# Layout of the bf16 expert copies in DRAM: three runs of 128 rows by 2048 numbers instead of one run of 128 rows by 6144

## The diff under test

`wb` gets the shape of `moe_w`. The cast then reads and writes whole blocks in the same order; the load from `wb` takes three rows of 2048 numbers for each partition, from three places, instead of one row of 6144. Which experts are copied, when, and on which queues is unchanged.

```diff
-    wb_d = nc.dram_tensor("wb", [2, NE, 128, 6144], BF16, kind="Internal").ap()
+    wb_d = nc.dram_tensor("wb", [2, NE, 3, 128, 2048], BF16, kind="Internal").ap()
...
             def cast(l, ex):
                 if cast_w.busy():
                     pool.wait_ge(*cast_w.busy())
-                pool(pool.queue.dma_start(out=pieces(wb_d[l, ex], 3), in_=rows_of(wmoe_d[l, ex]))).then_inc(*cast_w.next(l, ex))
+                pool(pool.queue.dma_start(out=wb_d[l, ex], in_=wmoe_d[l, ex])).then_inc(*cast_w.next(l, ex))
...
                 if ex in CAST[l]:
                     s, v = wslot(l, ex)
                     sp.wait_ge(*cast_w.at(l, ex))
-                    sp(sp.queue.dma_start(out=v, in_=wb_d[l, ex])).then_inc(*ld_wb[s].next(l, ex))
+                    sp(sp.queue.dma_start(out=pieces(v, 3), in_=rows_of(wb_d[l, ex]))).then_inc(*ld_wb[s].next(l, ex))
```

## The program it belongs to

```python
combine = (group_onehot[:, :, None] * inner[:, None, :]).astype(h.dtype)  # (T,NG,EPG)
y = jnp.zeros_like(t)
for g in range(N_EXPERT_GROUPS):                          # 4 groups of 8 experts
    gu = jnp.einsum('td,edf->tef', t, w_gate_up[g])       # w_gate_up[e]: 1024 x 512
    gate, up = jnp.split(gu, 2, axis=-1)
    act = jax.nn.silu(gate) * up * combine[:, g, :, None]
    y = y + jnp.einsum('tef,efd->td', act, w_down[g])     # w_down[e]: 256 x 1024
...
for i in range(DEPTH):                                    # DEPTH = 2
    ...
    x = layer_norm(DEEPNORM_ALPHA * x + (1 + gt_m) * y, ...)
    h = x * (1 + sc_f) + sh_f
    y = hierarchical_moe(h, ...)
    x = layer_norm(DEEPNORM_ALPHA * x + (1 + gt_f) * y, ...)
```

## The kernel as it stood

| what | value |
|---|---|
| median of 3 runs | 1853.23 us (1840.19 to 1890.97) |
| profiled execution, its own time | 1838.26 us |
| its span on the slowest core (core 3) | 1835.6 us |
| spans of the 8 cores | 1809.5 to 1835.6 us |
| granted TensorE clock of the 8 cores | 0.868 to 0.875 |
| PE busy | 1315.8 us (72%) |
| DVE busy | 1208.4 us (66%) |
| DMA, moved over the span | 343.88 MB, mean 187 GB/s |
| chain that ended last, by engine | DMA 34%, PE 31%, DVE 25% |

### Profiler output for the unedited kernel

One profiled execution on the slowest core, in us unless ns is written; L12 is line 12 of the kernel. 1 busy time (PEld: TensorE's weight loads), 2 busy tenths in 40 slices (PEclk: granted clock), 3 DMA queues, 4 the chain that ended last, 5 costly groups with the idle time before them and its releaser, 6 DMA issues.

```text
span 1835.6 us, 26752 instructions; the slowest of 8 cores (1809.5 to 1835.6 us)
## 1 busy us (share of the span) xinstructions
PE 1315.8 (72%) x9847; PEld 795.0 (43%) x9847; DVE 1208.4 (66%) x2619; ACT 701.3 (38%) x1419; POOL 450.5 (25%) x579
## 2 busy tenths in 40 slices
PE   1479778786737766767069998899995476778766
PEld 1245445443425545544034554444452354556522
DVE  2155467886768645675277877688777676678658
ACT  1456566653522222221133454435342222223245
POOL 3131111001034435342201111011101353455222
PEclk9889899988858879788579999899998687889888
DMA  9979999967979899987997999999998579999787
GB/s 159 192 130 179 87 133 136 153 129 110 115 131 194 231 234 236 194 216 218 211 208 132 169 152 156 170 167 153 154 146 176 185 192 299 291 278 259 236 261 320
DMA packets 110835, 343.88 MB, mean 187 GB/s; under 512 B 30862, under 2 KB 30862, under 8 KB 106329
## 3 DMA queue, kind: packets, MB, share of 16 engines
q0 software_dynamic: 72160, 194.72, 66.0%
q1 hardware_dynamic: 38530, 147.28, 24.9%
HBM read 435.85 MB, written 154.15 MB: 321 GB/s over the span
## 4 chain that ended last, share of the span: by engine, by line
DMA 34%; PE 31%; DVE 25%; issue 4%; ACT 2%; POOL 1%; another core or an unknown queue 1%; DVEq 0%; SPq 0%; POOLq 0%; ACTq 0%
DMA sb_W<-moe_w 14%; PE bank L994 7%; DMA xd<-sb_hT 6%; DMA sb_A<-adaP 6%; PE bank L1097 4%; PE bank L1049 3%; PE bank L731 3%; DMA sb_W<-attn_w_qkvP 3%; PE bank L1060 3%; PE bank L1008 3%; DMA sb_x<-gmlp_w_inP 2%; PE bank L976 2%; DMA sb_hT<-xd 2%; PE bank L828 2%; DMA ys<-sb_Z,sb_slots 2%
## 5 line engine op out<-in xcount | busy, mean ns | idle before, releaser
L994 PE MATMUL bank<-sb_hT,sb_W 128*128 128x256 bf16 x1888 | 260.7, 299 | 92.6 <-DMA sb_W<-moe_w 92.6
L994 PEld LDWEIGHTS bank<-sb_hT,sb_W 128*128 128x128 bf16 x1888 | 196.8, 107 | 129.7 <-issue 94.9
L1295 ACT ACTIVATE sb_hT<-bank,sb_H 128x256 bf16<-128x256 f32 x256 | 130.4, 562 | 289.5 <-PE bank L976 270.3
L1789 DVE TENSOR_SCALAR sb_hT<-bank,sb_H 128x256 bf16<-128x256 f32 x256 | 126.8, 537 | 121.4 <-PE bank L976 114.4
L1097 PE MATMUL bank<-sb_W,sb_Z 128*128 128x512 bf16 x512 | 132.0, 405 | 0.0
L2007 POOL TENSOR_TENSOR sb_rstdt<-sb_mvt,sb_eps_t 128x1 f32<-128x1 f32 x48 | 8.9, 185 | 489.3 <-DVE sb_mvt L1514 489.3
L1049 PE MATMUL bank<-sb_x,sb_Z 128*128 128x512 bf16 x512 | 125.2, 389 | 3.2 <-ACT sb_Z L1218 2.7
L1060 PE MATMUL bank<-sb_x,sb_Z 128*128 128x512 bf16 x512 | 122.5, 383 | 6.8 <-DMA sb_x<-gmlp_w_inP 6.8
L2129 POOL DMA_INDIRECT ys<-sb_hT,sb_slots x88 | 90.2, 1025 | 108.1 <-DVE sb_hT L1810 95.1
L1810 DVE TENSOR_TENSOR sb_hT<-bank,sb_gtbf 128x512 f32<-128x512 f32 x176 | 109.6, 682 | 9.9 <-DMA ys<-sb_hT,sb_slots 6.5
L1008 PE MATMUL bank<-sb_W,sb_R 128*128 128x512 bf16 x472 | 115.1, 386 | 0.5 <-DVE sb_hT L1810 0.5
(11 more groups left out here) (303 smaller groups left out, 2884.7 us busy)
## 6 DMA issues: line engine op xcount, KB each, us to landing
wb<-moe_w POOLq DMA_DIRECT2D x34, 1536.0 KB, 27.6
sb_W<-wb SPq DMA_DIRECT2D x32, 1536.0 KB
sb_W<-moe_w POOLq DMA_DIRECT2D x27, 1536.0 KB
sb_W<-ys SPq DMA_DIRECT2D x64, 512.0 KB, 10.4
sb_A<-adaP POOLq DMA_DIRECT2D x30, 512.0 KB, 17.8
sb_x<-xin SPq DMA_DIRECT2D x16, 512.0 KB, 11.9
xd<-sb_x SPq DMA_DIRECT2D x16, 512.0 KB
sb_x<-gmlp_w_inP POOLq DMA_DIRECT2D x8, 1024.0 KB, 35.1
```

Source lines behind the costliest of these rows:

```text
L994: ins = pe(pe.queue.matmul(banks[b][:, f * 256:(f + 1) * 256], wgu[:, k, fc:fc + 128], hTe[i][:, k, :], start=(k == 0), stop=(k == 7)))
L1295: ins = act(act.queue.activation(out=hTe[e % 2][:, k, :], in_=banks[0][:, k2 * 256:(k2 + 1) * 256], func=AF.Identity, scale=H1[haff][:, k: ...
L1789: ins = dve(dve.queue.tensor_scalar(out=hTe[e % 2][:, k, :], in0=banks[1][:, k2 * 256:(k2 + 1) * 256], scalar1=H1[haff_i][:, k:k + 1], sca ...
```

## On the chip

Run time went up by 1.4%.

The kernel became slower: 1875.46 us, the median of 5 runs, against 1844.49 us. The ratio is 1.0139, with a 95% interval of 1.0103 to 1.0175, so about 26 us were lost; that is under 2%, but clear of noise. The prediction was 1836 us, within 1785 to 1910 us.

What follows compares the result with a forecast made beforehand. It took the expert stages as waiting for direct loads from moe_w, on DMA engines already 0.87 to 0.94 busy, and the cast stages as not bound by casts. 1853 - 30 + 13 = 1836 us, range 1785 to 1910 us.

Steps and rivals of the forecast that it cites:

- a change within 2%: Whole kernel: time staying within 2% of before, chance 0.45, against 0.28 for faster and 0.27 for slower.
- the sum: Whole kernel: 1853 us, less 30 us in the expert stages, plus 13 us for more load packets, giving 1836 us.
- That nothing of the cast stages lies on the path: Cast stages: not bound by casts, PE busy 405 of 440 us, copies needed hundreds of microseconds later; put at nothing.
- The packets of the cast: GpSimd's casts to DRAM: output becomes one unbroken 1.5 MB, instruction count and bytes unchanged; no time put on it.
- the way to the slower side: Casts in much longer packets or over fewer engines: xd transfers late some 5 us per tile, 1920 us; slower 0.27.
- The fixed cost of 8704 more load packets: Loads of copies: a quarter of 0.19 us per packet fixed, 26 us per engine, about half on the path, 13 us.
- The gain of 30 us in the expert stages: Before L994: smaller packets give direct loads a larger share, winning a third of PE's 92.6 us idle, 30 us.

## Looking back

### Why the prediction was wrong

The main cause of the measured outcome: the new layout makes both sides of a cast one unbroken run, and the cast was then cut into 48 packets of 16384 numbers that took 4.4 us each in attention, instead of 384 packets of 2048 numbers at 0.55 us. The software queue of the casts and SyncE's hardware queue take turns on the DMA engines packet by packet (1173 packets against 1176 in 90 us), so SyncE's queue fell from 23 packets a us to 13. In attention it held 1024 four-byte packets of a small store and, behind them, the xh stores, which put normalised tiles of attention's output into DRAM. One of these stores landed after 107.6 us (before: 30.0 and 52.4 us), the early norm rows that wait for them were issued at 312 us instead of 265 us, and DVE stood up to 31.1 us. The expert stage of layer 0 began 27 us later in the median core, and the kernel took 1.39% more. With only attention's ten casts long, it began 21 us later and the kernel took 0.81% more. With the casts cut at 2048 numbers again, everything else as changed, it took 1838.01 us (ratio 0.9960); with the casts long but that one small store moved out of the way, 1838.74 us (ratio 0.9968).

The Trainium skill's page "DMA: Bandwidth & Descriptors", section "Queues, rings and completion order", says that each DMA engine goes round between the queue rows it has work for, a whole packet at a time. The trace agrees: one packet for one packet, both with short cast packets only (463 against 465 in 20 us) and with 176 long ones of over 4 us each among them (1173 against 1176 in 90 us).

The measured time lies in the forecast's range, and a change within 2% had been given the best chance. But the kernel became slower where it was forecast to become faster, and neither term of the sum was found; that the range held is luck. Point by point:

- **That nothing of the cast stages lies on the path** is the step that failed; its cost was put at nothing and measured 0.81% (15 us) with only attention's casts long. The forecast said that a copy is needed only hundreds of microseconds later, and put nothing there. That holds for the casts themselves. But the engines they occupy also carry SyncE's small transfers, and in attention one of those is waited for. With only attention's ten casts made short, the kernel took 1848.56 us (ratio 0.9999); with only the 24 of the gated MLP made short, 1861.93 us (1.0081).
- **The packets of the cast.** In its main line the forecast kept them as they were, and weighed longer ones only as the way to the slower side, with the stores and loads of xd in the gated MLP late by 5 us a tile, 1920 us in all. The packets did become eight times as long, and DVE's wait for the loads of xd did grow, but the stage that mattered and the size were wrong. Where the casts stayed long and the attention stage was mended, the gated MLP took 460.7 us instead of 454.1, with DVE's wait 28 us in the median core instead of 19.5: some 7 us over all 16 tiles, where the forecast had 80. With long casts in layer 1 only, the stage took 460.4 us. Whether this small part is the difference between the changed kernel (1.0139) and the one with long casts in layer 0 only (1.0081) stays open, as their intervals overlap.
- **The fixed cost of 8704 more load packets**, put at 0.048 us each and 13 us on the path, is not there: three packets of 4 KB took 585 ns and one of 12 KB took 603 ns, so no fixed part shows. With the layout and the loads changed and the casts as before, the kernel took 1842.82 us, ratio 0.9973 (0.9936 to 1.0011).
- **The gain of 30 us in the expert stages**, from smaller load packets that give way to the direct loads sooner, did not come either. In that same kernel the expert stages took as long as before, from the first to the last matmul of the gate and up weights: 321.9 us against 321.5 in layer 0, and 284.6 us against 282.7 in layer 1, in the median core. PE still idled 101 us there for the direct loads, against 105 us before (median core; the cores lie between 77 and 119 us). The smaller packets did hold the copies back: their loads landed 15.5 to 18.0 us after issue (medians of single cores), against 11.0 to 14.2 us before. But the direct loads landed no sooner, after 20.4 to 23.8 us against 20.6 to 23.4. A likely reason is that the direct load and the loads of copies ask for the same total of work, on engines whose share is already 0.87 to 0.94 in these stages, and whoever goes first, the work has to be done. This last reason is argued from the shares and wasn't tested apart.

### What to carry to other kernels

Making a transfer contiguous on both sides can change how it is cut: look at its packet count and the time of one packet after the change, and cap the row (here 8 KB read and 4 KB written) where another queue has small transfers that something waits for. A background transfer is priced not only by its bytes but by the length of its packet, since each packet of the other queue waits for one of them. A store of single numbers, here 1024 packets of 4 bytes, pays this price most often and holds up all that stands behind it on its queue; issue it behind what is urgent.

### What the runs showed of the hardware

- Turns between the software and the hardware queue are even, to within three packets, while both have work: 350 to 350 in one stretch of 20 us, 463 to 465 in another, 1173 to 1176 in one of 90 us, though the packets were of 4 bytes on one side and up to 32 KB written on the other.
- The time of a casting packet nearly follows its length: 552 ns for 4 KB written, 4066 ns for 32 KB in the same stage and 4238 ns over the whole span. The longer one gains 4 to 8% of the engines' time for a cast, and the kernel gained nothing by it.
- A plain load packet of 12 KB took 603 ns and one of 4 KB 195 to 198 ns, so cutting 12 KB into three packets cost nothing here.
